# A hybrid decoder layer on eight cores: sample states with their four heads side by side, POOL's state loads in three groups, its copy of p behind k's sum, and an x load ahead of y stores

**Profile.** The page is one execution under the profiler, slowest core; times in us unless marked ns, Lnnn a source line. Parts: engine busy times, 40 slices in busy tenths (PEclk is TensorE's granted clock), DMA queues, the critical chain, the costliest instruction groups (busy, mean ns, idle before and its releaser), DMA issues.

```text
span 460.0 us, 8583 instructions; the slowest of 8 cores (453.7 to 460.0 us)
## 1 busy us (share of the span) xinstructions
PE 409.9 (89%) x2528; PEld 204.1 (44%) x2528; DVE 312.4 (68%) x662; ACT 235.8 (51%) x311; POOL 227.0 (49%) x316
## 2 busy tenths in 40 slices
PE   4797986998797999869699899999999999999984
PEld 4333443454443454334355445454544544445532
DVE  2496899657774475537456877777778686757656
ACT  4446975684423646327154363737282737363542
POOL 0753366736504285583735455463727272736530
PEclk9999999899999899989999999999999999999998
DMA  8999989975047309356215763536260705010202
GB/s 220 319 310 319 327 246 289 286 239 161 19 143 217 110 2 219 33 121 109 24 48 175 206 179 96 174 112 188 87 207 1 228 2 184 1 48 0 70 0 92
DMA packets 48940, 66.83 MB, mean 145 GB/s; under 512 B 11136, under 2 KB 32640, under 8 KB 48896
## 3 DMA queue, kind: packets, MB, share of 16 engines
q1 hardware_dynamic: 40448, 64.20, 45.1%
q0 software_dynamic: 8448, 2.10, 5.2%
HBM read 54.75 MB, written 13.63 MB: 149 GB/s over the span
## 4 chain that ended last, share of the span: by engine, by line
PE 45%; DMA 20%; DVE 12%; POOL 10%; issue 8%; SPq 2%; ACT 1%; POOLq 0%; DVEq 0%; ACTq 0%
PE ps_z L529 22%; DMA s_stage<-w_in 8%; PE ps_g L637 7%; PE ps_g L658 5%; DMA s_pst<-pT 3%; DMA s_ba<-w_in 2%; DMA yp<-s_x 2%; DMA s_xst<-w_gate 2%; DMA s_xst<-w_ple 1%; DVE s_ba L1318 1%; DVE s_stat L1279 1%; DVE s_tmp L1296 1%; DMA s_su<-st 1%; PE ps_z L503 1%; PE ps_g L670 1%
## 5 line engine op out<-in xcount | busy, mean ns | idle before, releaser
L529 PE MATMUL ps_z<-s_win,s_xt 128*128 128x512 bf16 x672 | 158.5, 382 | 1.2 <-ACT s_ba L1020 0.5
L529 PEld LDWEIGHTS ps_z<-s_win,s_xt 128*128 128x128 bf16 x672 | 62.7, 98 | 74.7 <-issue 9.4
L637 PE MATMUL ps_g<-s_wout,s_xt 128*128 128x512 bf16 x240 | 57.6, 387 | 1.3 <-DVE s_ba L1318 1.3
L658 PE MATMUL ps_g<-s_wgate,s_xt 128*128 128x512 bf16 x224 | 50.6, 379 | 2.4 <-DVE s_ba L1318 2.4
L1020 ACT ACTIVATE s_ba<-ps_g 128x1024 f32<-128x1024 f32 x14 | 14.3, 1024 | 53.8 <-PE ps_g L658 50.9
L503 PE MATMUL ps_z<-s_win,s_xt 128*128 128x512 bf16 x128 | 31.7, 394 | 4.8 <-ACT s_tmp L956 1.9
L637 PEld LDWEIGHTS ps_g<-s_wout,s_xt 128*128 128x128 bf16 x240 | 22.7, 99 | 28.1 <-issue 3.7
L658 PEld LDWEIGHTS ps_g<-s_wgate,s_xt 128*128 128x128 bf16 x224 | 21.9, 98 | 28.4 <-issue 2.5
L1004 ACT ACTIVATE s_xt<-ps_t 128x1024 bf16<-128x1024 bf16 x16 | 16.4, 1024 | 34.9 <-PE ps_t L623 34.9
L1575 POOL TENSOR_TENSOR s_kr<-s_tmp 128x512 bf16<-128x512 f32 x15 | 21.4, 1423 | 20.2 <-DVE s_tmp L1220 20.1
L1590 POOL TENSOR_SCALAR s_stat<-s_stat 128x1 f32<-128x1 f32 x17 | 4.5, 263 | 52.9 <-DVE s_stat L1228 52.9
(11 more groups left out here) (218 smaller groups left out, 840.0 us busy)
## 6 DMA issues: line engine op xcount, KB each, us to landing
s_stage<-w_in SPq DMA_DIRECT2D x17, 512.0 KB, 11.3
s_x<-x SPq DMA_DIRECT2D x16, 512.0 KB, 5.9
yp<-s_x SPq DMA_DIRECT2D x14, 512.0 KB, 3.0
s_xst<-xT SPq DMA_DIRECT2D x13, 512.0 KB, 5.4
s_ba<-w_in SPq DMA_DIRECT2D x7, 512.0 KB, 11.4
s_ba<-w_out SPq DMA_DIRECT2D x6, 512.0 KB, 5.5
s_stage<-st SPq DMA_DIRECT2D x10, 256.0 KB, 4.2
ss_out<-s_stage SPq DMA_DIRECT2D x10, 256.0 KB, 5.8
```

Source lines behind the costliest of these rows:

```text
L529: m = e.matmul(out=Z[n % 2], lhsT=T[p].A[:, k, :], rhs=win[:, k, nb * 512:(nb + 1) * 512], start=(k == 0), stop=(k == 7))
L637: m = e.matmul(out=bank, lhsT=c.A[:, k, :], rhs=wout[:, k, n * 512:(n + 1) * 512], start=(k == 0), stop=(k == 7))
L658: m = e.matmul(out=pair[:, n * 512:(n + 1) * 512], lhsT=c.A[:, k, :], rhs=wgate[:, k, n * 512:(n + 1) * 512], start=(k == 0), stop=(k == 7))
```

**Starting point.**

| what | before |
| --- | --- |
| time, median of 3 | 461.99 us |
| time of the profiled execution | 461.9 us |
| its span, slowest core (the cores: 453.7 to 460.0) | 460.0 us |
| PE, DVE, ACT, POOL busy, share of the span | 89%, 68%, 51%, 49% |
| DMA packets; of them under 512 B | 48940; 11136 |
| software queue (POOL's loads): packets, MB | 8448, 2.10 |
| one step of the loop, by the output projection's start on PE: step 5 to 6, 6 to 7, 7 to 8, 8 to 9 | 24.6, 28.4, 27.0, 27.7 us |
| the same, 9 to 10 and 10 to 11 | 24.2, 24.1 us |
| one `q_state` issue on POOL (L1637), median; landing | 0.77; 7.8 us |

**Task.**

```python
h = rms_norm(x, norm_pre)
z = h @ w_in                       # su, sv, sg | q, k, v, rg
v = layer_norm(gelu(sv), g)
a_out = silu(sg) * gelu(su) * (tril(w_s) @ v + b_s)        # chunks of 128
q, k = rotary(rq, pos), rotary(rk, pos) * dk ** -0.5
o, s_final = retention(q, k, rv, s0)       # per head: S_t = g S_{t-1} + k_t^T v_t; o_t = q_t S_t
b_out = silu(rg) * group_norm(o)
x = x + rms_norm(concat(a_out, b_out) @ w_out, norm_post)
x = x + sigmoid(x @ w_ple_gate) * (p @ w_ple_proj)
# outputs: y of the prompt and of the samples, s_final of both, v of the samples
# state_ret of the samples: (128, 4 heads, 128 dk, 128 dv), 16 sequences for each core
```

**Modification.** The host hands the states over as (16, 128, 512), with the four heads of one dk row side by side, and takes them back so; loads and stores of a state are then plain copies of 128 rows. POOL's 16 state loads stand in steps 5, 6 and 7 (5, 3 and 8 of them), all behind k's sum and `vh`. Its cast of p stands behind `vh` too, and the clearing of the masked q tiles in step 6 instead of 7. SyncE issues p's load 5 and the loads of x transposed and rope for position 6 ahead of y's first store, and the x load of position 6 ahead of y's third store.

```diff
-    st_in = din("st", [16, 4, 128, 128])
+    st_in = din("st", [16, 128, 512])
-    ss_out = dout("ss_out", [16, 4, 128, 128])
+    ss_out = dout("ss_out", [16, 128, 512])
...
-                e.dma_start(out=h4(S0f[i]), in_=st_in[b].rearrange("h d e -> d h e")).then_inc(d_s0[i], 16)
+                e.dma_start(out=S0f[i], in_=st_in[b]).then_inc(d_s0[i], 16)
...
-                e.dma_start(out=ss_out[b].rearrange("h d e -> d h e"), in_=h4(S0f[i])).then_inc(d_ss[i], 16)
+                e.dma_start(out=ss_out[b], in_=S0f[i]).then_inc(d_ss[i], 16)
...
             load_p(4)
+            load_p(5)
+            load_xT(6)
+            load_rope(6)
             store_y(0)
             load_x(5)
-            load_p(5)
             store_y(1)
+            load_x(6)
+            load_p(6)
             store_y(2)
             for p in range(5, NPOS):
-                if p < LAST:
+                if 5 < p < LAST:
                     load_xT(p + 1)
                     load_rope(p + 1)
                     load_x(p + 1)
...
-                e.dma_start(out=h4(S0b[b]), in_=st_in[b].rearrange("h d e -> d h e")).then_inc(sem["sqA" if b < 8 else "sqB"], 16)
+                e.dma_start(out=S0b[b], in_=st_in[b]).then_inc(sem["sqA" if b < 8 else "sqB"], 16)
...
                 rot(p, "q")
                 xTc(p + 1)
+                rot(p, "k")
+                vh(p)
                 pT(p + 1)
-                n = 8 * (p - SPOS + 2)
+
+                if p == SPOS - 3:
+                    for b in range(3):
+                        q_state(b)
+                if p == SPOS - 2:
+                    for b in range(5, 7):
+                        q_state(b)
                 if p == SPOS - 1:
                     e.wait_ge(d_y[4], 16)
-                if SPOS - 3 < p < SPOS:
-                    for b in range(n + 2, n + 5):
-                        q_state(b)
-                rot(p, "k")
-                vh(p)
-                if SPOS - 3 < p < SPOS:
-                    for b in range(n + 5, n + 8):
+                    for b in range(8, 12):
                         q_state(b)
                 rstd2(u)
+                if p == SPOS - 3:
+                    for b in range(3, 5):
+                        q_state(b)
+                if p == SPOS - 2:
+                    q_state(7)
+
+                    e.wait_ge(sem["ple"], 10)
+                    for bb in range(4):
+                        m = e.memset(QVM[bb], 0.0)
+                    m.then_inc(sem["qmz"], 1)
+                if p == SPOS - 1:
+                    for b in range(12, 16):
+                        q_state(b)
...
                 norm(p + 1)
-                if SPOS - 3 < p < SPOS:
-                    q_state(n)
-                    q_state(n + 1)
-                if p == SPOS - 1:
-                    for bb in range(4):
-                        m = e.memset(QVM[bb], 0.0)
-                    m.then_inc(sem["qmz"], 1)
```

More of the change, by code:

```diff
@@ L1821, in _prep @@
         in_maps.append({
-            "x": x, "xT": xT, "pT": pT, "st": state_ret[0, 16 * c:16 * c + 16],
+            "x": x, "xT": xT, "pT": pT,
+            "st": np.ascontiguousarray(state_ret[0, 16 * c:16 * c + 16].transpose(0, 2, 1, 3)).reshape(16, 128, 512),
             "w_in": w_in, "w_out": w_out, "w_gate": w_ple_gate, "w_ple": w_ple_proj,
@@ L1836 @@
     st_p = np.stack([outs[c]["sp_out"] for c in range(NCORES)], axis=0)[None]
-    st_s = np.concatenate([outs[c]["ss_out"] for c in range(NCORES)], axis=0)[None]
+    st_s = np.concatenate([outs[c]["ss_out"].reshape(16, 128, 4, 128).transpose(0, 2, 1, 3) for c in range(NCORES)], axis=0)[None]
     v_s = np.concatenate([outs[c]["v_out"].reshape(16, 8, 512) for c in range(NCORES)], axis=0)[None]
```

**Estimate beforehand.** TensorE was taken to bound the loop. Gains of 2.7 + 5 + 0.5 + 2 = 10.2 us, with later steps full of TensorE work and the tail untouched, gave a forecast of 452 us, range 448 to 457 us.

**After the run.** Change in run time: -3.1%.

The kernel after takes 446.3 us (median of 4 runs, 445.88 to 447.44) against 461.02 us before (459.93 to 462.23): a ratio of 0.9687, 95% interval 0.9655 to 0.9718. That is about 14.4 us off, where 10.2 were forecast. All times and ratios leave out four executions of 470 to 494 us, three of the experiments and one of the kernel before, in which one die ran at a lowered clock.

A forecast was written before the change was run, and what follows sets the result against it.

The forecast's parts named there:

- Step 5: Step 5: TensorE's 3.0 us wait for k's sum, behind the cast of p, nearly all goes: 2.7 us.
- The stuck loads: Last state load of a batch, stuck on POOL 2.94 and 2.82 us, delays `mixb`; TensorE's 5.4 us waits shrink by 5.
- my remedy: A quarter of the pieces, and loads spread over three steps, should remove both stuck loads and `mixb` waits: 5 us.
- The clock: Matmuls following an idle stretch, there the waits for `mixb`, run at a lower rate; removing this gives about 0.5 us.
- the first f32 state load: 5.55 us on the chain, VectorE waiting and holding back k's halves; longer rows land about 2 us sooner: 2 us.
- The other side: Step 7: eight issues at 0.77 us delay group norm's root 1.5 to 3 us, stuck queue moves there: 465 us; slower 0.03.

**Why the prediction was wrong in size and right in direction.**

**The main cause.** Before the change, POOL's 8th and 16th state load were stuck for 2.94 and 2.82 us each, with `susg`, `mixb` and k's sum behind them in program order. The cause is the end of the descriptor ring of POOL's queue, the scratch memory of fixed size into which POOL writes what the DMA engines are to do: when only this room was raised from 4096 to 4608 bytes a partition, with layout and order of before, both stalls vanished and the kernel took 452.75 us (ratio 0.9795). The new layout needs 144 packets for a load in place of 528, so 16 loads never reach the end; alone it gave 452.22 us (ratio 0.9767), the larger part of the whole change's ratio of 0.9687. On the slowest core steps 6 and 7 took 58.83 us together before, 49.57 us with the larger ring alone and 46.65 us after the whole change. A stall lasts until the load before has landed: in all six stalls looked at, on the slowest cores of three kernels, the stuck load went out 0.4 us behind that landing (landings 3.3 to 9.3 us after the issue, stalls of 2.82 to 7.54 us), and with the larger ring the load at the ring's end, issued 5.8 us behind the one before, did not stall. What the queue's software does there no trace shows.

**Step 5: right for the slowest core.** The prediction said that the wait for k's sum in step 5 would go once the cast of p no longer stood ahead of it, for 2.7 us. The wait was 2.62 us and went; with the moved cast and loads alone step 5 took 23.32 us in place of 24.66 and the kernel 456.73 us (ratio 0.9873). The 3.0 us that I read as step 5's was the longer of the two waits for k's sum, which stands in step 7 and ends at 202.71 us. The page shows one core, the slowest; on the seven others this wait was 1.1 us at most and no lowered clock followed, so the gain there counts only because the slowest core sets the time.

**The stuck loads: the remedy right, the reason wrong, the price too small.** I counted the waits for `mixb`, 5.4 us of which 5 would go, and took the reason to be a queue full of the small pieces of earlier loads. The waits went. But the stall at the 8th load also held back k's sum in step 7, where TensorE waited 3.04 us more; I had taken this wait for step 5's, and step 5's for one in the step from 8 to 9. With the larger ring alone 1.10 us of it stayed, and 0.8 of the 5.4 us for `mixb`. And the queue was not full: seven loads issued in a row in the old layout did not stall, and the next, at the ring's end, did. Fewer pieces helped because 16 loads then never reach the ring's end, which I had not thought of; that part was luck. Spreading the loads over three steps, the other half of my remedy, removed no stall: with the new order and the old layout they were 6.33 and 7.54 us long, and the kernel took 455.67 us (ratio 0.9855).

**The clock: the term that was mis-sized.** I gave 0.5 us for "the matmuls that follow an idle stretch at a lower rate". On the slowest core it was 5.1 us: three stretches of about 3.4 us at half clock, 1.7 us each, one behind each of three idle stretches of 2.6 to 3.6 us. These 4.6 us too little are why the time fell below the forecast range, and account for nearly all of the missing gain; the rest of the terms were off both ways, by 3.0 us too little (the wait in step 7) and 1.8 us too much (the first f32 state load, below). Rows that should have warned: in the chain that ended last eight matmuls of the output projection took 2.87 and 2.82 us instead of 1.73, and eight of the input projection 2.96 us, and the windows of steps 5 and 7 of the kernel before show clocks of 0.95 and 0.89 (the third value from the end):

```profile
151.00:175.60 24.60, 24.14 (x143) 11.73 (x142) 15.34 (x32) 12.71 (x17) 14.92 (x21) 0.95 0.27 47
...
204.00:231.00 27.00, 23.33 (x123) 10.80 (x121) 15.48 (x32) 11.39 (x15) 15.84 (x25) 0.89 0.53 70
```

**The first f32 state load: wrong.** I expected 2 us in the step from 8 to 9, by a state load that lands sooner. That step went from 27.27 to 27.10 us. In the kernel before the load had landed at 253.60 us, while VectorE worked without a gap from 251.77 us to the update that reads it at 257.30 us. In the kernel after VectorE works through just as well, and TensorE waits for the masked copies of v (L1356) and the update (L1366) as before:

```profile
236.43 0.69 DVE L1315 TENSOR_TENSOR s_vx<-s_su,ps_g 128x512 bf16<-128x512 f32 x1
237.04 2.51 DVE L1356 TENSOR_SCALAR s_stage<-s_vh,s_cf 128x512 bf16<-128x512 bf16 x4
239.47 1.21 DVE L1332 SCALAR_TENSOR_TENSOR s_ba<-s_ba,ps_g 128x1024 f32<-128x1024 f32 x1
240.60 0.68 DVE L1223 TENSOR_TENSOR s_tmp<-ps_z,s_rope 128x512 f32<-128x512 f32 x1
241.20 0.68 DVE L1224 TENSOR_TENSOR s_tmp<-ps_z,s_rope 128x512 f32<-128x512 f32 x1
241.80 0.87 DVE L1366 SCALAR_TENSOR_TENSOR s_su<-s_su,ps_g 128x128 f32<-128x128 f32 x4
```

The state load stood on the chain, yet the engine that uses it had other work for 3.7 us after it had landed.

**The sum by rows, on the slowest core.** Idle time of TensorE that went: 2.6 in step 5, 5.4 for `mixb`, 3.0 in step 7. Clock: 5.1. The step from 8 to 9: 0.2. Together 16.3 us. Against this the kernel after reached step 5's stretch 0.9 us later (the first gate matmuls start at 121.31 for 120.40 us), ahead of the steps that the change speeds up; the cores of the kernel before lie further apart there (118.01 to 120.91 us). That leaves 15.4 us, and the spans differ by 15.6.

**The other side.** I had warned that an issue might keep its 0.77 us, that eight of them in step 7 would starve TensorE, and that the stuck queue would merely move there. It did not come: an issue fell to 0.56 us, and the step took 23.33 us. With the new order and the old layout the last part of that warning was true, a stall of 7.54 us in step 7 and 28.75 us for the step.

**What to carry to other kernels.**

When POOL issues loads and one issue in several is stuck with no releaser shown, count the loads: stalls at equal numbers of packets point to the end of the descriptor ring, and fewer, longer pieces or a slightly larger ring remove them, or place them where POOL has nothing urgent behind. Price an idle stretch of TensorE by the windows that follow it, not only by its wait: here each one of 3.03 us or more brought a stretch of half clock that cost about 1.7 us again, and half of those between 2.15 and 2.99 us did. Look at the other cores before pricing a wait of the slowest: the one in step 5 stood on one core of eight. Before crediting a faster load on the chain, look whether the engine that uses it was idle until it landed.

**What the runs showed of the hardware that was not expected.**

- POOL stalled at the 8th and 16th load of 528 packets with a ring of 4096 bytes a partition, in three kernels with different orders and on all eight cores of each, and at none with 4608 bytes or with 144 packets for a load.
- Seven loads of 528 packets issued in a row did not stall, while the next one did for 7.54 us.
- One issue takes 0.77 us with four short rows a partition and 0.56 us with one long row, so 384 packets less save 0.21 us, and most of an issue does not depend on the number of pieces.
- With the cast of p and SyncE's loads moved alone, TensorE waited twice on each core, 1.6 to 1.9 us and 1.7 us long and 5.7 to 5.8 us apart. On one core of eight a slow stretch followed (clock 0.50 and 0.66 in the windows from 198 to 202 us); on the seven others none did. The same pattern of waits thus costs 1.7 us of clock on one core and nothing on another.
